# The probabilities' scaling by one over their sum: four copies on ScalarE in place of one product on VectorE

## The diff under test

The reciprocal of the sums stays on VectorE, and moves from the end of its step to the front of it. The product of the probabilities (128x512 bf16) with it is taken off VectorE; ScalarE does it in place as four copies of 128x128, each with one head's reciprocal as its scale, ahead of the next unit's exponentials. The transposes wait for ScalarE's copies, not for VectorE's product.

```diff
             def exps(i):          # ScalarE
-                if i is None or i >= NU:
+                if i is None:
+                    return
+                if 1 <= i <= NU:
+                    e.wait_ge(dve_rd, i)
+                    for k in range(4):
+                        e.activation(out=P[:, (i - 1) % 3, k, 0:128], in_=P[:, (i - 1) % 3, k, 0:128], func=AF.Copy,
+                                     scale=rden[:, (i - 1) % 3, k:k + 1]).then_inc(act_n, 1)
+                if i >= NU:
                     return
                 e.wait_ge(dve_max, i + 1)
...
-            def normalise(i):     # VectorE
+            def invert(i):
                 e.wait_ge(act_e, 4 * i + 4)
+                if i >= 3:
+                    e.wait_ge(act_n, 4 * (i - 2))
                 e.reciprocal(out=rden[:, i % 3], in_=den[:, i % 3]).then_inc(dve_rd, 1)
-                e.wait_ge(dve_rd, i + 1)
-                tt(P[:, i % 3, :, 0:128], P[:, i % 3, :, 0:128],
-                   rden[:, i % 3].unsqueeze(2).broadcast_to([128, 4, 128]), ALU.mult).then_inc(dve_n, 1)
...
             def attend(s):        # VectorE
                 if s is None:
                     return
+                if 0 <= s - 1 < NU:
+                    invert(s - 1)
                 if s < NU:
                     select_max(s)
                 if 0 <= s - 3:
                     gated(s - 3)
                 if 0 <= s - 2 < NU:
                     split(s - 2)
-                if 0 <= s - 1 < NU:
-                    normalise(s - 1)
...
             def turn(i):          # TensorE
-                e.wait_ge(dve_n, i + 1)
+                e.wait_ge(act_n, 4 * i + 4)
```

More of the change, by code:

```diff
@@ L207, in build_nc @@
     dve_bs, dve_ag, dve_ln, dve_gate, dve_mx = sem("dve_bnstats"), sem("dve_bnaggr"), sem("dve_ln"), sem("dve_gate"), sem("dve_mixadd")
-    dve_cp, dve_max, dve_rd, dve_n, dve_pt, dve_at = sem("dve_sel"), sem("dve_max"), sem("dve_rden"), sem("dve_norm"), sem("dve_pt"), sem("dve_attn")
+    dve_cp, dve_max, dve_rd, act_n, dve_pt, dve_at = sem("dve_sel"), sem("dve_max"), sem("dve_rden"), sem("act_norm"), sem("dve_pt"), sem("dve_attn")
     dve_m, dve_a, dve_fr, dve_o = sem("dve_outmul"), sem("dve_resid"), sem("dve_fsum"), sem("dve_y")
```

## What the kernel has to compute

```python
h = rms_norm(x, norm_g) * (1 + scale) + shift          # scale, shift, gate from c @ w_ada
q, k, v, g_attn, u, v_s, g_sgu = split(h @ w_in)
scores = einsum('bnqhgd,bnshd->bnhgqs', qb, k_ext) / 8   # blocks of 128 queries, 256 keys
scores = where(band, scores, -inf)                      # a causal window of 128
probs = softmax(concatenate([scores, sink]), -1)[..., :-1]
attn = einsum('bnhgqs,bnshd->bnqhgd', probs, v_ext) * silu(g_attn)
sgu = u * (tril(w_s) @ layer_norm(v_s) + b_s) * silu(g_sgu)
x = x + gate * (concatenate([attn, sgu]) @ w_out)
return rms_norm(x, final_g)
```

## The kernel as it stood

| | us |
|---|---|
| median of 3 runs | 616.04 (615.04 to 618.09) |
| the profiled execution's own time | 615.92 |
| its span, the slowest core of 8 (core 5) | 614.6 |
| spans of the 8 cores | 603.6 to 614.6 |
| busy in the span: TensorE / VectorE / ScalarE / GpSimd | 519.5 / 273.7 / 142.8 / 123.6 |
| share of the span in the chain that ended last: TensorE / DMA / VectorE / ScalarE | 61% / 22% / 7% / 3% |
| start of VectorE's window selection for the first unit of successive `ga` groups | 275.16, 285.64, 296.55, 307.39, 318.89 |
| the stretch 285.50 to 296.50: TensorE / VectorE / ScalarE busy | 9.88 / 7.78 / 3.95 |
| the stretch 433.00 to 474.00: TensorE / VectorE / ScalarE busy | 41.00 / 30.09 / 13.00 |

### One profiled run, no edit

The page is one execution under the profiler, slowest core; times in us unless marked ns, Lnnn a source line. Parts: engine busy times, 40 slices in busy tenths (PEclk is TensorE's granted clock), DMA queues, the critical chain, the costliest instruction groups (busy, mean ns, idle before and its releaser), DMA issues.

```text
span 614.6 us, 8618 instructions; the slowest of 8 cores (603.6 to 614.6 us)
## 1 busy us (share of the span) xinstructions
PE 519.5 (85%) x2976; PEld 247.2 (40%) x2976; DVE 273.7 (45%) x527; ACT 142.8 (23%) x400; POOL 123.6 (20%) x137
## 2 busy tenths in 40 slices
PE   0345786899999989988998989499999889999992
PEld 0343333344444448433333433144444334444440
DVE  1354111201111044367676565277778654645434
ACT  1565100100011142234332120103333131111220
POOL 5120010100000031000001101030000432877761
PEclk9998587899999989999999989799999899999997
DMA  8999999999959999996099564559990970353423
GB/s 235 238 268 205 157 157 150 162 157 159 135 63 193 140 133 164 153 164 93 2 135 115 66 96 53 85 71 162 164 154 8 270 135 1 140 204 138 158 117 137
DMA packets 61565, 85.02 MB, mean 138 GB/s; under 512 B 1274, under 2 KB 57682, under 8 KB 58196
## 3 DMA queue, kind: packets, MB, share of 16 engines
q0 software_dynamic: 55728, 55.58, 66.2%
q1 hardware_dynamic: 4612, 28.33, 13.3%
q10 hardware_dynamic: 1184, 0.57, 0.5%
HBM read 131.66 MB, written 8.39 MB: 228 GB/s over the span
## 4 chain that ended last, share of the span: by engine, by line
PE 61%; DMA 22%; DVE 7%; issue 5%; ACT 3%; POOL 1%; DVEq 0%; another core or an unknown queue 0%; ACTq 0%; POOLq 0%; SPq 0%
PE pp L750 59%; DMA ring<-w_ada 12%; DMA ring<-w_out 5%; DMA aT<-x 4%; DMA hTa<-ln_g 1%; DVE pp L621 1%; ACT vn L422 1%; ACT sb_P L482 1%; PE pp L844 1%; DVE aT L521 1%; ACT tnha L496 1%; DVE sb_nmax L629 1%; DVE sb_P L515 1%; DVE sb_lnst L699 1%; PE pp L771 1%
## 5 line engine op out<-in xcount | busy, mean ns | idle before, releaser
L750 PE MATMUL pp<-hTa,ring 128*128 128x512 bf16 (+1 forms) x816 | 186.5, 387 | 5.9 <-DVE hTa L521 5.9
L750 PE MATMUL pp<-ring,aT 128*128 128x512 bf16 x512 | 116.0, 386 | 6.4 <-DMA ring<-w_out 2.9
L750 PEld LDWEIGHTS pp<-hTa,ring 128*128 128x128 bf16 x816 | 78.8, 100 | 105.8 <-issue 23.3
L482 ACT ACTIVATE sb_P<-pp,sb_nmax 128x129 bf16<-128x129 f32 x128 | 45.7, 372 | 168.8 <-DVE sb_nmax L629 168.8
L750 PEld LDWEIGHTS pp<-ring,aT 128*128 128x128 bf16 x512 | 50.0, 99 | 67.1 <-issue 11.7
L750 PE MATMUL pp<-ring,hTa 128*128 128x512 bf16 (+1 forms) x400 | 68.2, 328 | 0.0
L397 POOL TENSOR_TENSOR hTa<-hTa 128x512 f32<-128x512 f32 x31 | 51.0, 1651 | 30.8 <-DVE hTa L515 28.6
L515 DVE TENSOR_TENSOR hTa<-pp,sb_gate_bc 128x512 f32<-128x512 f32 x32 | 22.1, 690 | 56.2 <-PE pp L750 56.0
L750 PEld LDWEIGHTS pp<-ring,hTa 128*128 128x128 bf16 x400 | 32.8, 99 | 33.7 <-issue 8.0
L321 POOL DMA_DIRECT2D ring<-w_ada x10 | 11.6, 1169 | 159.1 <-PE pp L750 159.0
L509 ACT ACTIVATE cacta<-hTa 128x512 bf16<-128x512 f32 x32 | 20.2, 632 | 85.5 <-POOL hTa L397 81.1
(11 more groups left out here) (116 smaller groups left out, 491.7 us busy)
## 6 DMA issues: line engine op xcount, KB each, us to landing
ring<-w_ada POOLq DMA_DIRECT2D x10, 2048.0 KB, 41.3
ring<-w_in POOLq DMA_DIRECT2D x8, 2048.0 KB, 38.1
aT<-x SPq DMA_DIRECT2D x9, 1024.0 KB, 10.1
ring<-w_out POOLq DMA_DIRECT2D x4, 2048.0 KB, 26.7
hTa<-x SPq DMA_DIRECT2D x8, 1024.0 KB, 6.0
y<-hTa SPq DMA_DIRECT2D x7, 1024.0 KB, 3.9
vn<-w_ada POOLq DMA_DIRECT2D x2, 2048.0 KB, 40.0
aT<-w_in POOLq DMA_DIRECT2D x1, 2048.0 KB, 48.9
```

The source lines that it names most:

```text
L482: e.activation(out=P[:, i % 3, k, 0:129], in_=SC[:, k, 0:129], func=AF.Exp, bias=nmax[:, i % 3, k:k + 1], accum_out=den[:, i % 3, k:k + 1] ...
L750: return e.matmul(out, lhsT=lhs, rhs=rhs, start=start, stop=stop)
```

## Expected

TensorE was taken to bound the kernel nearly everywhere, with a loop of dependences left in the ga groups; 0.4 us over six periods, 2.5 us, plus 0.3 at the edges: 616.0 - 2.8 = 613.2 us, range 610.5 to 617.0.

## On the chip

New time over old: 0.9958, so close to no change.

| | before | after |
|---|---|---|
| median, us | 616.27 (615.04 to 619.62, 20 runs) | 614.25 (20 runs) |
| ratio after to before | | 0.9958 (0.994 to 0.9977) |
| span of the slowest core, profiled execution | 614.6 | 611.5 |
| busy: TensorE / VectorE / ScalarE | 519.5 / 273.7 / 142.8 | 518.7 / 253.4 / 183.3 |
| first selection of unit 0 to first selection in the `vs` groups (median of 8 cores) | 80.24 | 77.76 |

The account below looks back on a forecast made before the run.

Parts of the forecast that it names:

- The waits of 4.3 us should go: In the ga groups, TensorE's ten waits for the scaled probabilities, 4.3 us in all, vanish since copies run a step ahead.
- The loop that is left takes 10.07 us, a saving of 0.4 us per group: Plain ga group: first selection through second unit's last exponential to next scores, 9.8 us plus 0.27 for the reciprocal, was 10.48.
- the way from the last exponential to the next selection, put at 0.55 us by estimate: End of the ga loop: next scores and signals add about 0.55 us to 9.25 us, making 9.8.
- The reciprocal adds 0.27 us: On VectorE, between gate product and second selection, the moved reciprocal lengthens the loop by about 0.27 us.
- Six periods, and 0.3 us at the edges: Over the ga stretch: 0.4 us saved in each of six periods, 2.5 us, and perhaps 0.3 us at its edges.
- The copies fit beside the selection and the maximum: On ScalarE, four copies of at most 0.35 us, up to 1.4 us, fit beside 1.8 us of selection and maximum.
- the prediction's strongest way to the other side: Copies outlast the maximum; with the reciprocal, 14 unit steps lengthen by 0.3 us, 620 us; slower by over 0.5%: chance 0.08.
- The later loads shift along: After the ga stretch, loads released by TensorE's progress move earlier too, so the 2.8 us gain reaches the end.

Follow-up runs that it names:

- the exchange: Against the changed kernel, VectorE does the two masks of unit s-2 ahead of the gate product of unit s-3; 612.34 us, ratio 0.9953.

## Looking back

### Why the prediction was right

The prediction was that the kernel gets 2.8 us faster, to 613.2 us with a range of 610.5 to 617.0, with 0.43 for faster by over 0.5% and 0.49 for within 0.5%. The measured time is 614.25 us, a ratio of 0.9958 (0.994 to 0.9977), which is 2.6 us or 0.4%.

In what follows, the "stretch" is the 80 us in which seven groups of large matmuls each begin two attention units. A "period" is the time from one group's first window selection on VectorE to the next group's; the "plain group" is the period with no other work mixed in.

**The main cause** is that VectorE's last result of a group's second unit, the one TensorE waits for, comes 0.90 us sooner: before, the scaling product was the last and ended 3.70 us after the start of the second unit's selection; now the second mask is the last and ends at 2.80 us. Removing this from the end of VectorE's step made the stretch 2.48 us shorter, 77.76 us where it was 80.24. With the scaling left out altogether, neither product nor copies, the stretch takes 77.81 us. So the whole gain comes from VectorE's side of the change, and the copies on ScalarE are free there. (What the moved reciprocal contributes was not measured by itself.)

**"The waits of 4.3 us should go."** These are the waits of TensorE's transposes for the scaled probabilities, and they went. But they were not the gain: with the product left on VectorE and only moved ahead of the masks, these waits fell to 0.4 us and the kernel became slower, 618.56 us, ratio 1.006 (1.0037 to 1.0082). TensorE's waits for the masked probabilities had grown from 0.8 to 7.7 us. The prediction did not take the 4.3 us for the gain, and that kept it right: it asked for the period of the loop that remained.

**"The loop that is left takes 10.07 us, a saving of 0.4 us per group."** The prediction's loop ran through the exponentials: from the first selection to the second unit's last exponential, and then to the next scores. In three of the six periods this is what the trace shows. The scores start 0.13 to 0.15 us after the exponentials' end, and with VectorE's masks put ahead of its product of output and gate, which let TensorE's work ahead of the scores start 0.11 us earlier, these three periods did not move (10.30, 10.48 and 11.07 us). In the plain group, for which the 10.07 us were worked out, another route is longer: the second mask, TensorE's products with V, its transposes, then the scores. It takes 10.02 us on the slowest core (276.47 to 286.49) and 10.11 on the median one, where it was 10.48 and 10.47. The saving is 0.46 and 0.36 us. With the exchange the plain group fell to 9.96 us, and the exponentials hold it there.

**That 10.07 came so close to 10.02 and 10.11 is in part luck.** The prediction's own loop, as the exchange laid it bare, takes 9.96 us, and two terms of its sum were off in opposite directions: the reciprocal, put at 0.27 us, added 0.08; the way from the last exponential to the next selection, put at 0.55 us by estimate, took 0.65 (0.15 to the scores and 0.50 from them to the selection). The other route, which the prediction had left out, brought the plain group back up by 0.06 to 0.15 us.

**The 0.90 us give 0.4 for a reason that can be read.** Before, the products with V ran while TensorE waited for the scaling product; now they stand behind the last wait, and take 0.34 us from their start to that of the transposes. That leaves 0.56 us. The time from the second selection to the next first one fell on the slowest core by 0.54: from 4.77 us (280.87 to 285.64) to 4.23 (282.26 to 286.49). The first half, with the reciprocal in it, rose from 5.71 to 5.79 us, which makes 0.46. In the three periods that the exponentials hold, they take another 0.05, and the saving is 0.42.

**"The reciprocal adds 0.27 us."** It adds 0.08 (5.71 to 5.79 us from first to second selection). The 0.27 us before were the reciprocal and the wait of the product for its result; the selection needs no such wait. This is the term of the sum that was most wrong.

**"Six periods, and 0.3 us at the edges."** The six periods of the median core fell by -0.07, 0.42, 0.36, 0.42, 0.39 and 0.42 us, in all 1.94 us; the first, which grew by 0.07, doesn't gain, as its scores wait for the exponentials (0.88 us before, 0.87 after) and not for the product. In the fifth TensorE has 16 matmuls more to do (1.05 us) and waits for nothing ahead of the second unit; what it gained there is the first unit's wait for the product (0.47 us before). The stretch from the last of them to the groups that follow gave 0.53 us, from 15.91 to 15.38, where the first unit's transposes had waited 0.55 us for the product; the second unit's waited for nothing before either. The sum is 2.47 us, of a stretch shorter by 2.48: fewer periods than counted, and a larger edge.

**"The copies fit beside the selection and the maximum."** They do, 1.28 us against 1.4 at most, with 0.55 us to spare ahead of the second unit's exponentials. With 0.82 us more of copies per unit the stretch grew by 1.20 us, so the margin is real and small. This is also the answer to the prediction's strongest way to the other side, copies that run past the maximum and cost 0.3 us per unit: with four copies it did not come about.

**"The later loads shift along."** From the first selection behind the stretch to the next one it is 11.66 us in both kernels, and the 2.6 us of the whole kernel agree with the 2.48 of the stretch within the interval (1.4 to 3.7). So nothing shows that the gain was given back later. The waits for the loads themselves don't settle it: on the slowest core TensorE waits 17.3 us for `w_ada` before and 16.1 after, but they differ by more than that from core to core (10.0 to 17.3 us before, 11.6 to 16.1 after).

### What to carry to other kernels

When an engine waits for the last operation of another's step, taking that operation away wins only up to the next thing that comes out of the same step, or up to the next loop; work out both periods, not the length of the wait. A wait that is put out by reordering comes back elsewhere if the engine's sequence between two signals stays as long. Work may be given to an engine that is busy a third of the time, but what counts is the slack at the place where it is put: here 0.55 us, found by reading the idle time just ahead of the next operation on the chain.

### What the runs showed of the hardware

- A ScalarE copy of 128x128 bf16 takes 387 ns with a per-partition scale from memory and 293 ns with a constant scale, and such copies follow one another every 0.30 and 0.20 us (four in 1.28 us and in 0.91 us). The Trainium skill, "ScalarE: Activation LUTs", section "What ACT_TABLE_LOAD costs", gives 186 ns + 0.833 ns per element, about 93 ns more for each pointer operand, and an overlap of about 93 ns; by estimate that makes 293 and 386 ns, one copy every 0.20 and 0.29 us, and this case agrees.
- On VectorE the removed product of 128x512, bf16 by an f32 reciprocal broadcast along each head, took 695 ns, while each mask, 128x512 with all operands bf16 (one of them in PSUM), took 412 to 414 ns. The Trainium skill, "VectorE: DVE Perf Modes", section "What auto-detection actually checks", says that the packed bf16 mode is taken if every tensor is 16-bit with step one; the two durations agree with that. Whether a bf16 reciprocal laid out in full would have halved the product was not tried.
- On VectorE the window selection, which doesn't need the reciprocal's result, started 0.08 us after the reciprocal's start; the product, which needs it, started 0.27 us after. The two are different operations, so how much of the 0.19 us is the wait was not separated.
- The two masks, one behind the other on VectorE, overlap a little in the trace: they take 0.41 us each and start 0.33 us apart.
- The second unit's scores started 0.13 to 0.15 us after the end of the last exponential's accumulator read, wherever that read was the last thing they needed (three periods on eight cores).
